# A four-layer hybrid decoder trunk: layer 0's states loaded ahead of x's second block, its opening copies behind the first norm, and new stream priorities

### What is the reference?

```python
for layer in range(4):
    hp, hs = rmsnorm(xp, norm_w[layer]), rmsnorm(xs, norm_w[layer])
    # even: proj = h @ w_in (4224 columns)
    #   y_a = a_b * short_conv(a_c * a_h) * silu(a_z)
    #   r, k, v, wl, al = token_shift(shift_in, shift_prev, mu)       # states of the sample group
    #   decay and a from low-rank products of wl and al; y = groupnorm(wkv7_scan(...)) + bonus; y_b = y * silu(b_z)
    # odd: proj = h @ w_in (2560 columns)
    #   y_c = (pool_mix(p) @ pool_w) * pool_scale * silu(c_z)
    #   y_d = u * (tril(spatial_w) @ layernorm(v) + spatial_b) * silu(d_z)
    out = concat([y_a, y_b]) @ w_out        # or y_c, y_d
    xp, xs = xp + op, xs + osm
y_prompt, y_sample = rmsnorm(xp, final_norm_w), rmsnorm(xs, final_norm_w)
```

### What was edited?

Three things. The loads of layer 0's shift and convolution states are issued before the loads of x's second block, not after. In layer 0 the step "even" is planned once the first block's norm is planned, not at once. And the numbers that the planner goes by are changed: the ranks of the streams of both kinds of layer (lower goes first), the share of fill-in matmuls (`BUSY`), and the delay taken for a hop to GpSimd. No tile, no instruction's shape and no computation changes; the order of instructions on each engine does, and the number of fill-in matmuls.

```diff
--- before.py
+++ after.py
@@ -319,9 +319,9 @@
 }
 WAYS = {k: [[(x[0], float(x[1:])) for x in way.split()] for way in w.split("|")] for k, w in WAYS.items()}
 SETS = dict([(k, LN_EXP) for k in ("nfin", "p4", "k3", "e4", "d3")] + [(k, SILU_TANH) for k in ("lorb", "pt", "e1", "a3", "m1", "vz")])
-HOPS = dict(P=0.1, A=0.1, V=0.1, G=0.1)
+HOPS = dict(P=0.1, A=0.1, V=0.1, G=0.071)
 TICK = 1.0
-DRAIN = 0.0
+DRAIN = 0
 BANKT = 0.01
 FENCES = ("init", "even", "wopen", "evenout", "oddload", "evenload", "odd", "finish")
 SWITCH = 1.41
@@ -331,7 +331,7 @@
 
 
 
-STRETCH, BUSY = 3.4, 2.2
+STRETCH, BUSY = 3.4, 2.021
 SHARE = dict([(k, 0.45) for k in ("wt", "wa", "wn", "wr")] + [(k, 0.3) for k in ("cx", "cu", "ch", "cy", "sx1", "sx2", "sx3", "sx4")])
 KEEP, KEPT = 0.08, 0.055
 
@@ -649,7 +649,7 @@
 
 def gen_lora(P, L, items):
 
-    yield from until(P, lambda: L == 0 or P.past.get(("ends", L - 1), 0) == 5)
+    yield from until(P, lambda: P.did("hT", 0, 0) if L == 0 else P.past.get(("ends", L - 1), 0) == 5)
     P.step("even", L=L)
     P.past["even", L] = P.since
     for tb in range(NTB):
@@ -1008,10 +1008,10 @@
             it["eends"] = ([("HS",) + it["id"] + (q,) for q in range(2)] if smp else
                            [("Hb", L, pg, tb * 8 + 8), ("Hp", L, pg, tb * 8 + 7)])
             items.append(it)
-    return [Stream(1, gen_chains(P, L, items)), Stream(2.8, gen_epis(P, L, items)), *[Stream(2 + 0.1 * j, gen_batches(P, L, items, j)) for j in range(2)],
-            Stream(4.3, gen_lora(P, L, items)), Stream(1.8, gen_joins(P, L, items)), Stream(1.7, gen_part(P, L, items, "k", "j1")),
-            Stream(4.3, gen_decays(P, L, items)), Stream(2.5, gen_part(P, L, items, "r", "j2")),
-            Stream(4.8, gen_part(P, L, items, "v", "j3")), Stream(lambda: 0.5 if P.claims else 0 if P.past.get(("mixA", L), 0) < 2 * P.past.get(("preps", L), 0) else 5, gen_mixAs(P, L)), Stream(0, gen_evenx(P, L)), Stream(4, gen_out(P, L)), Stream(2.7, gen_adds(P, L)), Stream(0, gen_norms(P, L + 1))]
+    return [Stream(1, gen_chains(P, L, items)), Stream(3.09, gen_epis(P, L, items)), *[Stream(2 + 0.1 * j, gen_batches(P, L, items, j)) for j in range(2)],
+            Stream(3.37, gen_lora(P, L, items)), Stream(1.8, gen_joins(P, L, items)), Stream(1.7, gen_part(P, L, items, "k", "j1")),
+            Stream(4.74, gen_decays(P, L, items)), Stream(2.04, gen_part(P, L, items, "r", "j2")),
+            Stream(4.88, gen_part(P, L, items, "v", "j3")), Stream(lambda: 0.5 if P.claims else 0 if P.past.get(("mixA", L), 0) < 2 * P.past.get(("preps", L), 0) else 5, gen_mixAs(P, L)), Stream(0, gen_evenx(P, L)), Stream(5, gen_out(P, L)), Stream(2.98, gen_adds(P, L)), Stream(0, gen_norms(P, L + 1))]
 
 
 
@@ -1125,7 +1125,7 @@
 def odd_streams(P, L):
     return ([Stream(1.6, gen_odd(P, L)), Stream(0, gen_xloads(P, L))] + [Stream(2.8, gen_d1s(P, L, s)) for s in range(3)] +
             [Stream(3.3, gen_mixCs(P, L, s)) for s in range(2)] +
-            [Stream(5, gen_gates(P, L)), Stream(4.4, gen_out(P, L)), Stream(4.2, gen_adds(P, L)), Stream(3, gen_norms(P, L + 1))])
+            [Stream(3.95, gen_gates(P, L)), Stream(4.4, gen_out(P, L)), Stream(2.67, gen_adds(P, L)), Stream(1.37, gen_norms(P, L + 1))])
 
 
 def make_plan():
@@ -1135,8 +1135,8 @@
     even = ["lora", ("b", 0), ("b", 1), ("a", 0), "z", ("a", 1), ("b", 2), ("b", 3), ("a", 2), ("a", 3), ("out", 0), ("out", 1)]
     begin = ["lora", ("a", 0), ("b", 0), ("b", 1), ("a", 1), "z", ("b", 2), ("b", 3), ("a", 2), ("a", 3), ("out", 0), ("out", 1)]
     odd = ["v", ("c", 0), ("c", 1), ("uz", 0), ("uz", 1), ("out", 0), ("out", 1)]
+    P.step("evenload", L=0)
     P.step("xload", L=-1, tb=1)
-    P.step("evenload", L=0)
     for L in range(4):
         P.want(L, *(begin if L == 0 else even if L % 2 == 0 else odd))
     lay(P, [Stream(1.7, gen_first(P))] + [s for L in range(4) for s in (even_streams(P, L) if L % 2 == 0 else odd_streams(P, L))])
```

### What did one profiled run look like?

How to read it: one execution, slowest core, us unless ns; L and a number is a source line. 1 busy time by engine, 2 the same in 40 slices (tenths; PEclk the granted TensorE clock), 3 DMA queues, 4 the chain that set the end, 5 groups by cost and what they waited for, 6 DMA issues and landing times.

```text
span 2213.5 us, 63982 instructions; the slowest of 8 cores (2203.5 to 2213.5 us)
## 1 busy us (share of the span) xinstructions
PE 1870.0 (84%) x23334; PEld 1112.5 (50%) x23334; DVE 1360.4 (61%) x2669; ACT 1243.6 (56%) x2569; POOL 409.4 (18%) x514
## 2 busy tenths in 40 slices
PE   3788888878888797899989788878888889888998
PEld 1344556645545554444444455565545565444444
DVE  1576575556656645766665767745567674576666
ACT  3666676645576635562256666564567663556323
POOL 0023233223213200000002323213213230000000
PEclk8899999888999899999999999988899999999999
DMA  8120000110101246342261100021101123533306
GB/s 189 48 40 2 17 3 17 32 39 31 21 2 21 41 152 165 92 110 49 84 201 39 21 3 2 3 50 34 38 11 22 21 41 135 153 109 99 67 23 228
DMA packets 66740, 135.87 MB, mean 61 GB/s; under 512 B 9728, under 2 KB 21248, under 8 KB 62848
## 3 DMA queue, kind: packets, MB, share of 16 engines
q1 hardware_dynamic: 60384, 94.80, 13.0%
q0 software_dynamic: 6048, 36.98, 9.4%
HBM read 126.69 MB, written 42.04 MB: 76 GB/s over the span
## 4 chain that ended last, share of the span: by engine, by line
PE 57%; ACT 14%; DVE 13%; issue 12%; DMA 2%; POOL 1%; SPq 1%; DVEq 0%; ACTq 0%; POOLq 0%
PE p L1164 36%; ACT L1466 3%; DVE hT L1765 3%; ACT work L1492 2%; PE p L1186 2%; PE p L1423 2%; PE py L1186 2%; PE p L1258 2%; PE p L1395 2%; PE p L1269 1%; PE p L1277 1%; DMA work<-spT 1%; PE px L1312 1%; PE px L1303 1%; ACT work L1482 1%
## 5 line engine op out<-in xcount | busy, mean ns | idle before, releaser
L1164 PE MATMUL p<-hT,ws 128*128 128x512 bf16 (+2 forms) x4176 | 828.2, 354 | 71.4 <-DVE hT L1765 21.3
L1164 PEld LDWEIGHTS p<-hT,ws 128*128 128x128 bf16 x4176 | 380.8, 102 | 437.5 <-issue 146.1
L1466 ACT ACT_TABLE_LOAD x207 | 265.6, 1283 | 4.8 <-PEq L2292 1.1
L1503 ACT ACTIVATE work<-work 128x512 bf16<-128x512 f32 (+1 forms) x200 | 106.0, 559 | 125.8 <-DVE work L1774 38.2
L2170 POOL TENSOR_TENSOR Hp<-Hsum,eend 128x128 f32<-128x128 f32 x128 | 65.7, 513 | 546.0 <-DVE Hsum L1896 543.6
L1482 ACT ACTIVATE work<-p,prm 128x512 f32<-128x512 f32 (+1 forms) x130 | 81.6, 627 | 117.4 <-PE p L1164 101.9
L1164 PE MATMUL p<-yTa,ws 128*128 128x512 bf16 (+1 forms) x640 | 145.8, 351 | 0.0
L1164 PE MATMUL p<-yTb,ws 128*128 128x512 bf16 (+1 forms) x640 | 145.5, 350 | 0.0
L1774 DVE TENSOR_TENSOR work<-work,p 128x512 f32<-128x512 f32 (+1 forms) x160 | 94.4, 604 | 76.2 <-PE p L1164 66.6
L1186 PE MATMUL p<-cb 128*128 128x128 bf16 x1742 | 134.1, 240 | 2.4 <-DVE yTa L2076 1.2
L1896 DVE TENSOR_TENSOR Hsum<-Hp,px 128x128 f32<-128x128 f32 x128 | 36.5, 285 | 159.4 <-PE px L1313 147.0
(11 more groups left out here) (192 smaller groups left out, 3630.2 us busy)
## 6 DMA issues: line engine op xcount, KB each, us to landing
xd<-work SPq DMA_DIRECT2D x96, 256.0 KB, 2.5
work<-xd SPq DMA_DIRECT2D x96, 256.0 KB, 5.4
work<-xT SPq DMA_DIRECT2D x64, 256.0 KB, 7.4
ws<-w_even POOLq DMA_DIRECT2D x14, 1024.0 KB, 8.7
ws<-w_odd POOLq DMA_DIRECT2D x14, 1024.0 KB, 8.6
yT<-work SPq DMA_DIRECT2D x32, 256.0 KB, 2.1
ws<-w_even POOLq DMA_DIRECT2D x8, 768.0 KB, 7.3
Hs<-swkv SPq DMA_DIRECT2D x8, 512.0 KB, 3.7
```

Source lines behind the costliest of these rows:

```text
L1164: ins = mm(M.ps[ps[0]][:, cols], lhsT=M.WS[slot[0]][:, w0 + k * 128:w0 + (k + 1) * 128], rhs=src(k, sl), start=k == 0, stop=k == 7)
L1466: e.add_instruction(mybir.InstLoadActFuncSet(name=M.nc.get_next_instruction_name(), engine=mybir.EngineType.Activation, act_func_set_id=fu ...
L1503: A(out=M.b[k % 2][:, 0:n], in_=M.xb[tb % 2][:, k, 0:n], func=AF.Square).then_inc(*B.on("act_norm", ("sq",) + s["b"]))
```

### How long did it take before?

| what | us |
|---|---|
| time, median of 3 runs (lowest to highest) | 2265.96 (2213.31 to 2351.76) |
| the profiled execution's own time | 2214.58 |
| its span, slowest core (core 3) | 2213.5 |
| spans of the other cores | 2203.5 to 2212.7 |
| busy: TensorE / its weight loads | 1870.0 / 1112.5 |
| busy: VectorE / ScalarE / GpSimd | 1360.4 / 1243.6 / 409.4 |
| mean granted TensorE clock, core 3 | 0.929 of full speed |

### Faster or slower?

The kernel now needs 1.3% less time.

| what | before | after |
|---|---|---|
| lowest of the timed runs, us | 2213.31 | 2185.63 |
| median of all timed runs, us | 2240.65 (2213.31 to 2351.76, 4 runs) | 2246.03 (2185.63 to 2318.99, 4 runs) |
| ratio, 95% interval | | 0.9865 (0.9823 to 0.9908) |
| span of the profiled execution, slowest core, us | 2213.5 | 2184.6 |
| spans of the eight cores, us | 2203.5 to 2213.5 | 2171.1 to 2184.6 |

The two medians of all runs hold disturbed executions (one die slowed), more of them after than before; the ratio leaves those out and is what counts. It says 1.35% faster: 30 us of 2213.

A forecast was written before the change was run, and what follows sets the result against it. The prediction took TensorE to bound the kernel, busy 1870 of 2213.5 us, with 343 us idle to win. It summed 2213.5 - 10 (opening) - 3 (priorities) = 2200 us, range 2165 to 2240.

The forecast's parts named there:

- the opening: Start of the run, first 40 us, where TensorE waits 18.5 us for hT: 10 us of gain in the sum.
- the priorities: New order in every layer, with shorter handovers between layers: nothing to 5 us of gain, some 25 us of spread either way.
- Layer 0's state loads and opening copies hold up the first norm: On VectorE at the start: slices of hT can start at about 21.1 instead of 34.83 us, removing 13.7 us.
- About 10 us of it stay: Of 13.7 us at the start, about 10 remain after copies, x's later second block and the second norm's waits.
- what the forecast took off for x's second block and the next weights: From 30 us on, the second norm waits for these loads: another 2 us of the opening's gain left there.
- the forecast's way to the other side: All engines: waits behind norms and additions, lower clock from fewer fill-ins; idle up 69 us, about 2269 us; chance 0.05 (over 2% slower).

### Why the direction was right and the size too small

The kernel became 1.35% faster (ratio 0.9865, interval 0.9823 to 0.9908), some 30 us, where 13 us had been forecast. The time lies inside the forecast's range of 2165 to 2240 us, but by the width of the range more than by the sum: the opening was put too high and the priorities far too low. **The main cause is the new order of the steps, not the opening.** In the traces the change is 34.6 us shorter (median of the cores). Of these, 6.3 lie ahead of the end of layer 0's norms, in the opening; 17.7 lie in the odd stretches, each from the first norm ahead of an odd layer to the last norm ahead of the next even layer or to the end; and 10.6 lie in the even stretches, each from the last norm ahead of an even layer to the first norm behind it. (A norm here is that of one block of tokens; each layer has five.)

- *Layer 0's state loads and opening copies hold up the first norm, and without them it starts 13.7 us earlier.* This held. VectorE began the slices of hT at 22.41 us where it had begun at 34.83, and TensorE its first projection at 28.02 instead of 40.44: 12.4 us on the slowest cores, 13.3 in the median.
- *About 10 us of it stay.* This was too much. With the opening alone changed the kernel took 0.9974 of the time (0.9925 to 1.0024), and its trace was 4.2 us shorter; in the full change 6.3 us were left at the end of layer 0's norms. The step that was too small is what the forecast took off for x's second block and the next weights, 2 us, with the copies and the later issue of x in the 3.7 us taken off in all; it was 7 (13.3 less 6.3). TensorE ran into the weights: in the median of the cores it waited 5.3 us for them (1.86 and 5.27 us on the slowest core), where before it had not waited for them at all. The longer wait is for a run that the program issues when x's second block has landed, and nothing in the change brings that forward: 36.1 us after and 34.7 before, in the median. The loads of x's third block, which wait for the first block's hT, now go out 12 us earlier (23.24 for 35.66 us) and share the DMA engines with it, which are 93 and 94% busy from 30 to 40 and from 40 to 50 us (65 and 98% before); the weights took 13.0 us to land in place of 11.3. The second norm's last sum stands behind the projection that waits, so its slices of hT begin 5.5 us earlier, not 13.3. How much of the wait is the later issue and how much the fuller DMA was not set apart.
- *The priorities are worth nothing to 5 us.* This is the term that was mis-sized: the planner's numbers together were worth some 24 us (30 less the 6.3 of the opening). No row had backed the forecast's figure. The new ranks alone shortened the odd stretches by 16.2 us in the trace, but lengthened layer 2's even stretch by 11.2, and took 0.9963 of the time (0.992 to 1.0005). One of them alone, the even layers' additions moved from 2.7 to 2.98 and so behind the odd layers' layernorm chains at 2.8, gave 10.3 of those 16.2 us and 0.998 of the time (0.997 to 0.9989). TensorE's order at the handover then has work of the odd layer where fill-ins had stood. In the change, from layer 1's first norm to its last there are 54 fill-ins fewer and 11 other matmuls more, with the same busy time (88.93 against 88.58 us), and layer 1 has that much less left (142.79 against 145.96 us busy). The rest came with the other ranks, 4.3 us of it at the handover from layer 1 to layer 2 (66.4 us in place of 70.7).
- *The hop to GpSimd*, 0.1 to 0.071 us in the planner's sums, was not weighed in the forecast at all. Alone it took 1.0031 of the time (0.9973 to 1.0088). With everything else of the change it is worth 14 us: the change with this number put back took 0.993 (0.9917 to 0.9943) instead of 0.9865. The difference lies in the even stretches, 8.4 us in layer 0 and 8.2 in layer 2. So the parts do not add up: the opening, the fill-in share, the ranks and the hop, each alone, sum to 0.3%, and together they made 1.35%. Without the hop they do: 0.6% in sum, 0.7% measured.
- *Fewer fill-ins would lower the clock*, the forecast's way to the other side. They did not: the mean granted clock, median of the cores, is 0.936 after and 0.931 before. Nor did they bring the gain, though TensorE is busy for 26 us less after and idle for as long (340.0 against 343.8 us, medians), which looks like it. With their share alone lowered, 270 fill-ins fewer, the kernel took 1.0002 of the time (0.9966 to 1.0037): TensorE was busy for 16.0 us less and idle for 12.7 more. With the new ranks it was not quite so. The change with the old hop has the same order of VectorE and ScalarE in layer 2's even stretch as the kernel with the new ranks alone, and 109 fill-ins fewer there: the stretch was 6.7 us shorter (732.2 against 738.9). In layer 0's, 105 fewer made no difference (727.3 and 726.5).

ScalarE has 8 table loads fewer (207 to 199) of 1283 ns each, 10.3 us of its time. The Trainium skill, ScalarE activation tables: per-element evaluation and per-set limits, section What a function is on this engine, puts the step between functions of two sets at one load of 1283 ns; this trace agrees. It is not where the gain comes from: with the one rank of the additions moved alone the loads are 199, as few as in the change, and the kernel gained 4.4 us.

What stays open is why the even stretches are shorter with the hop and the ranks together. In layer 0 the change has some 90 fill-ins fewer there than without the hop, and TensorE is busy for 7.7 us less and idle for as long (122.7 against 122.4). In layer 2 it has as many, and a granted clock of 0.946 against 0.936 (medians of the cores). No single wait was isolated, and the clock of one execution was not set apart from its order. All four parts together were measured, and the three without the hop; no pair of them was.

### What carries over to other kernels?

Follow an early gain to the next thing that all of it waits for: a start 13 us earlier was worth 4 to 7, since the next weights hung on a load that had not become earlier, and the early start let other loads out beside it. In a kernel whose order is fixed by a planner, small numbers of the planner are changes of the program: look at which ranks cross each other and count the steps that move, before giving such an edit no weight, and give it a wide range. Judge such edits together as well as alone, for one of them had no effect alone that the time could show, and 14 us beside the others. Before a difference in one stretch of a trace is read, look how far that stretch scatters between kernels that have the same order there: here it was up to 4 us in 730.

### What did the runs show of the hardware that was not expected?

With the old ranks, leaving out 270 of 3070 dummy matmuls made no difference to the time within 0.4% either way, and none to the granted clock (0.931 to 0.934 on the eight cores without them, 0.929 to 0.935 with them). Another order of the same work moved an even stretch of some 726 us between 7 us shorter and 11 us longer (718.9 to 734.4 us in layer 0, where it was 725.8 before; 723.8 to 738.9 in layer 2, where it was 727.7), with nothing else changed but the number of fill-ins and of table loads. A first norm 13 us earlier made the load of a later block of x start 12 us earlier, and the weights issued in between took 13.0 us to land in place of 11.3 (medians of the cores).
